# Two-layer encoder trunk on eight cores: the first layer's attention set among the pieces of the projection of q, k and v, and half of its output projection in plain float32

## The chip, the cores and the metric

One Trainium2 chip (trn2), all of its 8 cores, one launch. Nothing passes between the cores. The metric is device time in microseconds of the slowest core. The profile shows one execution on that core.

## The reference, cut to what matters

256 tokens of width 2048 go through two layers, all in float32. In the first, q, k and v come from one 2048 x 6144 projection; 16 heads have two maps of 64 dimensions each, and the second map's softmax is subtracted from the first's.

```python
def diff_attention(h, w_qkv, ...):          # layer 0
    q, k, v = split(h @ w_qkv)
    q = rms_norm(q per 64, q_g) * 64 ** -0.5; k = rms_norm(k per 64, k_g)
    s = q . k + bias(rel_bias), masked to chunks of 64 up to the query's own
    p = softmax(s);  a = p[map 0] - lam_full * p[map 1]
    o = rms_norm(a @ v per head of 128, subln_g) * (1 - lam_init)
    return o @ w_o

def peer(h, w_query, sub_keys, u, v):       # after each attention
    q = h @ w_query; scores against 2 x 128 sub-keys; top 16 of 16 x 16 per head, 8 heads
    a = gelu(u[experts] . h);  return sum (softmax * a) * v[experts]
```

x = x + diff_attention(norm(x)); x = x + peer(norm(x)); then k and v of the second layer, its sliding-window attention with sinks, and peer again.

## The kernel before

Each core computes the tokens that its output rows depend on: a window tile of 128 tokens and, for keys and values alone, a far tile of 128. It finishes 32 tokens of its own in the second layer.

**Projections.** `WEIGHTS` (line 62) lists qkv (12 groups of 512 columns), o0 (4), pq0 (4, the query projection of the first experts) and kv (1). A group is 8 pieces; a piece is 128 rows x 1024 words, that is two steps of 128 along the contraction. Two pieces are a unit of 1 MB. Units come through a ring of 8 in SBUF (`raw`), asked for by SyncE in the order of `RING_ORDER` (line 97), each as soon as the unit eight before it is free (`freed`, line 303). Float32 accuracy comes from splitting: ScalarE rounds a piece to float32r (`split_hi`, line 333, op at L339), VectorE makes the remainder (`split_lo`, L346), and TensorE runs three float32r matmuls for each step and tile (`project_pe`, line 383, L401 to L403): high x high, high x low, low x high. There are three split buffers (`SPLITS`), so ScalarE and VectorE are at most three pieces ahead of TensorE. All groups of qkv, o0, pq0 and kv go this way.

**The order of work** is written out by hand. Each engine runs its own program: a loop over the pieces with a `beside(g, x)` hook that issues the other work of that engine at a fixed piece, before the piece's matmuls on TensorE, behind the piece's split on ScalarE and VectorE. All are joined by counting semaphores.

**qkv.** Groups 0 to 3 are q (window tile only: 6 matmuls a piece), 4 to 7 are k and 8 to 11 are v (both tiles: 12 a piece). A finished q or k group is evacuated with the norm's factor (L1328), squared, averaged, rooted, scaled per 64 columns (`piece_square` to `piece_scale`, lines 475 to 503), turned by TensorE (`piece_turn`, line 508) and copied to qT or kT (`piece_out`, line 527). VectorE computes 32 rows of relative bias; POOL stores them to DRAM (L1138), reads them back skewed into four ring units named "bias" (32 DMAs at L1148), which stand in `RING_ORDER` ahead of o0's, and adds the mask to each (L1151).

**Attention** (lines 545 to 714) follows the last group of v. Per head: scores of both maps (L554) to two banks, bias and least value on VectorE (`least`, L652), Exp on ScalarE (L604), the two maps combined (`combine`, L661 to L663), two transposes (L564), a copy (L614), two products with v (L572), out (L668), square (L620). `own_biases` (L580) picks the core's own rows of bias, once in four heads. After 12 and 16 heads come the sub-norm's mean, root and scale (L685, L597, L691), and quarters of the result are turned (L444) and split (L449, L454) into the operand hT of o0.

**o0 and pq0.** o0 runs group by group. `residual_beside` evacuates each finished group into h (L1346), multiplies by the gain row (L432), turns it and splits it, as quarter of pq0's operand. Beside groups 2 and 3 of pq0, VectorE runs the selection of head 0 (`select_step`), at whose end idx is ready (L991) and POOL asks for the first expert rows (`experts_pool`, L1020). 128 slots of experts (u row, dot product at L1036; v row, scaled sum at L1085 with plain float32 operands), kv, the second layer and 32 more slots follow.

## Time and profile before

| | us |
|---|---|
| median of 3 runs | 1617.87 (1615.26 to 1619.15) |
| the profiled execution's own time | 1617.54 |
| span of its slowest core (core 4) | 1614.8 |
| spans of the eight cores | 1605.5 to 1614.8 |
| PE busy in the span | 1084.0 (67%) |
| DVE busy | 787.0 (49%) |
| ACT busy | 354.3 (22%) |
| POOL busy | 441.4 (27%) |
| mean DMA rate | 302 GB/s |

The span runs from the first to the last instruction of one core, so the execution's own time is a little longer. Times in the rows are from the span's start. PE is TensorE, DVE VectorE, ACT ScalarE, POOL GpSimd. A busy share of the whole span mixes stages with different limits. In a timeline row stand start, duration, engine, line, operation, what is written and read, the count, and in brackets the idle time ahead of it and what ended it. A matmul's duration overlaps with the next one's start; the distance between starts is its cost. A float32 matmul shows as two instructions.

### The profile page before, as it was taken

To read this page: it belongs to the slowest core of one execution; us is meant where nothing else is said; L and a number is where in the kernel's file an instruction comes from. 1 tells how busy PE (TensorE), PEld (TensorE's weight loads), DVE (VectorE), ACT (ScalarE), POOL (GpSimd) and SP (SyncE) were. 2 spreads that over 40 slices of the span, in tenths; PEclk is the share of its full clock that TensorE was granted. 3 is DMA by queue.
4 is the path that set the end of the run, shared out by engine and by line. 5 is a ranking of instruction groups with operands and counts; after the bars stand their busy time and mean duration, and the time that the engine had idled before them with its cause. 6 is when DMAs were issued, how large, how long until landed. Compare 5 with 4: busy or idle time off the path is not lost.

```text
span 1614.8 us, 10468 instructions; the slowest of 8 cores (1605.5 to 1614.8 us)
## 1 busy us (share of the span) xinstructions
PE 1084.0 (67%) x3670; PEld 572.4 (35%) x3670; DVE 787.0 (49%) x1226; ACT 354.3 (22%) x669; POOL 441.4 (27%) x381
## 2 busy tenths in 40 slices
PE   4999996899937576675675766756756856713233
PEld 3688885578713222232232222322322411200000
DVE  4955647788876565533333333333331410273332
ACT  4844432677511111100000000000001320010000
POOL 1000035000234343443443424434330000143341
PEclk9989997988878787887887878878789857555555
DMA  9995563279699999999999999999999599999998
GB/s 288 307 325 184 183 179 108 105 252 329 213 335 340 342 329 340 339 344 334 340 338 340 338 338 340 337 338 337 342 340 326 201 331 343 320 338 343 335 341 292
DMA packets 69075, 487.29 MB, mean 302 GB/s; under 512 B 8288, under 2 KB 8432, under 8 KB 10528
## 3 DMA queue, kind: packets, MB, share of 16 engines
q0 software_dynamic: 48960, 345.79, 63.3%
q1 hardware_dynamic: 20064, 140.85, 26.0%
q8 instruction: 29, 0.48, 0.1%
q14 instruction: 22, 0.18, 0.0%
HBM read 485.56 MB, written 1.05 MB: 301 GB/s over the span
## 4 chain that ended last, share of the span: by engine, by line
DMA 46%; PE 33%; issue 8%; DVE 7%; POOL 3%; ACT 2%; SPq 1%; POOLq 0%; DVEq 0%; ACTq 0%
DMA raw<-in_u,idx 34%; PE ps L1085 13%; PE ps L401 6%; PE ps L402 5%; PE ps L403 5%; DMA raw<-in_v,idx 3%; DMA raw<-in_qkv 3%; DMA raw<-in_pq 3%; POOL raw L1020 3%; DVE wlo L346 2%; DMA raw<-in_bq 2%; PE ps L802 1%; ACT diag L1060 1%; DMA raw<-in_o 1%; ACT whi L339 1%
## 5 line engine op out<-in xcount | busy, mean ns | idle before, releaser
L1085 PE MATMUL ps<-raw,diag 128*128 128x512 f32 (+1 forms) x1280 | 580.1, 738 | 426.6 <-ACT diag L1060 353.2
L1036 DVE CUSTOM_DVE_ANT_0 raw<-raw,xg 128x2048 f32<-128x2048 f32 x160 | 366.8, 2292 | 515.6 <-DMA raw<-in_u,idx 515.6
L1085 PEld LDWEIGHTS ps<-raw,diag 128*128 128x128 f32 (+1 forms) x1280 | 225.7, 203 | 779.5 <-issue 402.4
L1020 POOL DMA_INDIRECT raw<-in_v,idx x160 | 213.2, 1333 | 496.4 <-PE ps L1085 466.8
L346 DVE TENSOR_TENSOR wlo<-raw,whi 128x1024 fp32r<-128x1024 f32 x168 | 222.0, 1330 | 116.3 <-ACT whi L339 115.9
L1020 POOL DMA_INDIRECT raw<-in_u,idx x160 | 181.8, 1136 | 309.0 <-DVE idx L991 230.0
L401 PE MATMUL ps<-whi,hT 128*128 128x512 f32 x464 | 197.0, 424 | 26.7 <-DVE wlo L346 24.7
L339 ACT ACTIVATE whi<-raw 128x1024 fp32r<-128x1024 f32 x168 | 176.8, 1058 | 164.5 <-PE ps L403 156.4
L402 PE MATMUL ps<-wlo,hT 128*128 128x512 f32 x464 | 191.1, 412 | 0.0
L403 PE MATMUL ps<-whi,hT 128*128 128x512 f32 x464 | 190.6, 411 | 0.0
L1060 ACT ACTIVATE diag<-ident,w 128x128 f32<-128x128 f32 x128 | 41.0, 389 | 345.6 <-DVE w L1029 337.5
L401 PEld LDWEIGHTS ps<-whi,hT 128*128 128x128 f32 x464 | 92.9, 200 | 58.3 <-DVE wlo L346 28.2
L1066 ACT ACTIVATE ga<-ua,rstd 128x4 f32<-128x4 f32 x40 | 11.9, 297 | 416.8 <-DVE ua L1036 416.8
L403 PEld LDWEIGHTS ps<-whi,hT 128*128 128x128 f32 x464 | 92.8, 200 | 21.6
L402 PEld LDWEIGHTS ps<-wlo,hT 128*128 128x128 f32 x464 | 93.0, 200 | 18.5
L1148 POOL DMA_DIRECT2D raw<-bias_rows x32 | 16.7, 530 | 152.9 <-DVE wlo L346 152.9
L802 PE MATMUL ps<-raw,pq1T 128*32 128x256 f32 x256 | 27.8, 585 | 10.5 <-DMA raw<-in_pq 9.8
L1153 POOL DMA_DIRECT2D g_row<-in_g_kv x1 | 0.6, 595 | 122.7 <-DVE xg L432 122.7
L802 PE MATMUL ps<-raw,bqT 128*32 128x512 f32 x128 | 21.7, 798 | 11.7 <-DMA raw<-in_bq 11.7
L802 PE MATMUL ps<-raw,o1T 128*32 128x512 f32 x128 | 21.4, 787 | 10.3 <-DMA raw<-in_o 10.3
L444 PE MATMUL ps<-ident,xg 128*128 128x128 f32 x64 | 13.8, 360 | 20.9 <-DVE xg L432 19.8
L1328 DVE TENSOR_SCALAR piece<-ps,rstd 128x512 f32<-128x512 f32 x13 | 9.3, 743 | 31.3 <-PE ps L802 31.3
(201 smaller groups left out, 569.8 us busy)
## 6 DMA issues: line engine op xcount, KB each, us to landing
raw<-in_qkv SPq DMA_DIRECT2D x48, 1024.0 KB, 19.9
raw<-in_o SPq DMA_DIRECT2D x32, 1024.0 KB, 8.6
raw<-in_pq SPq DMA_DIRECT2D x32, 1024.0 KB, 17.5
raw<-in_bq SPq DMA_DIRECT2D x16, 1024.0 KB, 10.8
raw<-bias_rows POOLq DMA_DIRECT2D x32, 128.0 KB, 3.3
raw<-in_kv SPq DMA_DIRECT2D x4, 1024.0 KB, 13.4
raw<-in_u,idx POOLq DMA_INDIRECT x160, 18.6
raw<-in_v,idx POOLq DMA_INDIRECT x160, 17.3
```

The lines of the kernel that those rows point to most:

```text
L339: nc.scalar.activation(whi[:, s % SPLITS, :], piece_raw(name, n), ACT.Copy).then_inc(hi_done, 1)
L346: nc.vector.tensor_tensor(wlo[:, s % SPLITS, :], piece_raw(name, n), whi[:, s % SPLITS, :].bitcast(F32), ALU.subtract).then_inc(lo_done, 1)
L401: nc.tensor.matmul(out, x_hi, w_hi, start=(k == 0), stop=False)
L402: nc.tensor.matmul(out, x_hi, w_lo, start=False, stop=False)
L403: last = nc.tensor.matmul(out, x_lo, w_hi, start=False, stop=(k == KC - 1))
L444: last = nc.tensor.transpose(turned_bank(c)[:, x, :], src[:, k * P:(k + 1) * P], ident[:, :])
L802: last = nc.tensor.matmul(ps[quadrant(g), to, 0:n], operand(k0 + x), rows[:, x, g, :], start=(k0 + x == 0), stop=(k0 + x == KC - 1))
L1020: g.indirect_dma_start(raw[:, unit % RING, :], None, d[kind + str(layer)], bass.IndirectOffsetOnAxis(ap=peers[layer]["idx"][:, k:k + 1], a ...
L1036: nc.vector.tensor_tensor_reduce(out=rows, in0=rows, in1=xg[:, :], scale=1.0, scalar=0.0, op0=ALU.mult, op1=ALU.add, accum_out=b["ua"][:, ...
L1060: nc.scalar.activation(b["diag"][:, x, 0:width], spread, ACT.Copy, scale=b["w"][:, j * G + x:j * G + x + 1]).then_inc(diag_ready, 1)
L1085: last = nc.tensor.matmul(to, peers[layer]["diag"][:, k % G, 0:width], raw[:, unit % RING, q * NB:(q + 1) * NB], start=(k == 0), stop=(k = ...
L1148: g.dma_start(bias(q)[s::SKEW], src).then_inc(bias_in[q], 16)
```

## The change

The groups of qkv come in the order q0 k0 q1 k1 v0 q2 k2 v1 q3 k3 v2 v3, and qT, kT and val hold two, one and two groups instead of all. The 16 heads' steps are laid on slots, one slot per piece, counted through qkv (0 to 95) and o0 (96 to 127): `SCORES` and `WEIGHS` give each head's slot, the other steps follow at fixed distances. The scores of the two maps are issued in successive slots into one bank, each map with a semaphore of its own. o0 goes by row quarters, all four groups in each, into four banks. `PLAIN` names quarters that TensorE takes as float32 straight from the ring, with no splits and one matmul for each step: quarters 0 and 1 of o0, and none of pq0 or another projection. Their operand oT lies in the first half of g_row, so the gain row of the first experts is loaded behind them. Bias blocks have two buffers of their own instead of four ring units; POOL loads and masks blocks 0 and 1 together, and each later one when a buffer is free. xf is asked for ahead of unit 1 instead of unit 4. The host lays out the weight units in the new order.

The core of the diff (the steps of `attend_act` and `attend_dve` are those of before, on slots):

```diff
+QKV = (("q", 0), ("k", 0), ("q", 1), ("k", 1), ("v", 0), ("q", 2), ("k", 2), ("v", 1), ("q", 3), ("k", 3), ("v", 2), ("v", 3))
+QK_GROUPS = tuple(g for g, (kind, _) in enumerate(QKV) if kind != "v")
+V_GROUPS = tuple(g for g, (kind, _) in enumerate(QKV) if kind == "v")
+
+PLAIN = {"qkv": (), "o0": (0, 1), "pq0": (), "kv": ()}
...
-    return [(g, x) for g in range(GROUPS[name]) for x in range(PIECES)]
+    groups = range(GROUPS[name])
+    if name == "o0":
+        return [(g, x) for c in range(QUARTERS) for g in groups for x in (2 * c, 2 * c + 1)]
+    return [(g, x) for g in groups for x in range(PIECES)]
...
+O0_SLOT = len(QKV) * PIECES
+U3_SLOT = O0_SLOT + 3 * PIECES
+SCORES = (28, 32, 36, 40, 44, 49, 54, 59, 68, 73, 78, 83, 92, 95, 98, 101)
+WEIGHS = (44, 46, 48, 51, 68, 70, 72, 74, 92, 94, 96, 98, 103, 106, 109, 112)
+SECOND, LEAST, EXPS, COMBINE, TURN, COPY = 1, 4, 5, 6, 7, 10
+OUT, SQUARE = 3, 4
+SUBLN_MEAN, SUBLN_ROOT, SUBLN_SCALE = 5, 6, 7
+O0_TURNS = (60, 83, 106, 120)
+O0_COPIES = (63, 86, 109, 121)
...
-    if _name == "o0":
-        for _q in range(KVH):
-            _ring("bias", _q)
...
-                return lo_done, PIECE0[name] + 2 * i + 2
+                n = 2 * i + 1
+                if (name, n) in SPLIT_NO:
+                    return lo_done, SPLIT_NO[name, n] + 1
+                return consumed, PIECE0[name] + n + 1
...
-            return raw[:, RING_AT["bias", q] % RING, :].rearrange("p (m t) -> p m t", t=T)
+            return bias_sb[:, q % 2, :, :]
...
+        def project_pe(pe, name, tiles_of, free, operand, beside, plain_of=None):
             for n, (g, x) in enumerate(pieces_order(name)):
-                if beside is not None:
-                    beside(n // PIECES, n % PIECES)
-                n_group = GROUP0[name] + g
-                bank = 2 * (n_group % 2)
-                if x == 0 and n_group >= 2:
-                    pe.wait_ge(evac, n_group - 1)
-                if g == 0 and x % (PIECES // QUARTERS) == 0:
-                    operand(x * QUARTERS // PIECES)
-                s = PIECE0[name] + n
+                beside(n, g, x)
+                bank = first_bank(name, g)
+                if x == 0:
+                    free(g)
+                if x % 2 == 0:
+                    operand(g, x // 2)
+                if plain(name, x):
+                    if x % 2 == 0:
+                        wait_landed(pe, RING_AT[name, n // 2])
+                    rows = piece_raw(name, n)
+                    for y in range(PIECE // NB):
+                        k = x * (PIECE // NB) + y
+                        last = nc.tensor.matmul(ps[:, bank, :], plain_of(k), rows[:, y * NB:(y + 1) * NB],
+                                                start=(k == 0), stop=(k == KC - 1))
+                    last.then_inc(consumed, 1)
+                    continue
+                s = SPLIT_NO[name, n]
...
+            if i == 4:
+                pe.wait_ge(o_done, 4)
+            if i == 5:
+                pe.wait_ge(ht_hi, hi_at(S_O0, 0))
+            if i == 6:
+                pe.wait_ge(o_done, 8)
+            if i == 7:
+                pe.wait_ge(ht_hi, hi_at(S_O0, 1))
...
+            if i < K1 and i % 2 == 0:
+                if t >= 2:
+                    a.wait_ge(scored, 4 * (t - 1))
+                ins = nc.scalar.activation(qT[:, t % 2, :, :], blocks(bank), ACT.Copy, scale=gqk[:, 0:1])
             elif i < K1:
-                b = 4 * (i - 4)
-                nc.scalar.copy(kT[:, b:b + 4, P:2 * P], blocks(bank))
-                ins = nc.scalar.copy(kT[:, b:b + 4, 0:P], blocks(bank + 1))
...
+        SCORE_BANK, PROB_BANK, WEIGH_BANK = 6, 7, 4
...
+        def scores(pe, n, m):
+            t, j = n // 4, n % 4
+            if m == 0 and j == 0:
+                pe.wait_ge(qk_out, 2 * t + 2)
+            if m == 0 and n >= 1:
+                pe.wait_ge(s_min, n)
+            if m == 1:
+                pe.wait_ge(first_scored, n + 1)
+            dims = slice(m * HD, (m + 1) * HD)
+            nc.tensor.matmul(ps[:, SCORE_BANK, m * T:(m + 1) * T], qT[dims, t % 2, j, :], kT[dims, j, :],
+                             start=True, stop=True).then_inc((first_scored, scored)[m], 1)
...
+        def turn(pe, n):
+            pe.wait_ge(a_ready, n + 1)
+            if n == 0:
+                pe.wait_ge(brow_ready, 1)
+            if n >= 1:
+                pe.wait_ge(pt_ready, n)
...
+        def weigh(pe, n):
+            t, j = n // 4, n % 4
+            if j == 0:
+                pe.wait_ge(evac, V_GROUPS[t] + 1)
+                pe.wait_ge(qk_out, (4, 6, 8, 8)[t])
+                if t in (1, 2):
+                    pe.wait_ge(ht_hi, hi_at(S_O0, t - 1))
+            pe.wait_ge(pt_ready, n + 1)
+            if n >= 2:
+                pe.wait_ge(o_done, n - 1)
+            for kt in range(2):
+                last = nc.tensor.matmul(ps[:, WEIGH_BANK + n % 2, 0:P], pt_sb[:, n % 4, kt * P:(kt + 1) * P],
+                                        val[:, t % 2, kt, j * P:(j + 1) * P], start=(kt == 0), stop=(kt == 1))
+            last.then_inc(pv_done, 1)
...
+        def attend_pe(pe, slot):
+            n = at(SCORES, slot - TURN)
+            if n is not None:
+                turn(pe, n)
+            n = at(WEIGHS, slot)
+            if n is not None:
+                weigh(pe, n)
+            n = at(SCORES, slot)
+            if n is not None:
+                scores(pe, n, 0)
+            n = at(SCORES, slot - SECOND)
+            if n is not None:
+                scores(pe, n, 1)
+            c = at(O0_TURNS, slot)
+            if c is not None:
+                turn_pe(pe, S_O0, c, xg)
...
+        def least(v, n):
+            if n == 0:
+                v.wait_ge(brow_stored, 16)
+            if n % 4 == 0:
+                v.wait_ge(bias_ready, n // 4 + 1)
+            v.wait_ge(scored, n + 1)
+            if n >= 2:
...
-                if unit == RING // 2:
+                if unit == 1:
                     sp.dma_start(xf[:, :], d["x_far"]).then_inc(far_in, 16)
...
+            def bias_load(q):
+                if q == 0:
+                    g.wait_ge(turned, QUARTERS * S_O0)
+                    g.wait_ge(sq_ready, QUARTERS * (N_FAR + 1))
+                if q >= 2:
+                    g.wait_ge(own_bias, q - 1)
...
+            bias_load(0)
+            bias_load(1)
+            bias_mask(0)
+            bias_mask(1)
+            for q in range(2, KVH):
+                bias_load(q)
+                bias_mask(q)
+            g.wait_ge(consumed, PIECE0["o0"] + 2 * PIECES)
+            g.dma_start(g_row[:, :], d["g_ffn0"].to_broadcast([P, D])).then_inc(g_in, 16)
...
+            def behind_o0(n):
+
+                if n in (0, 2, 4, 6):
+                    take_group(v, "o0", n // 2, take_residual)
+                if n in (1, 3, 5, 7):
+                    query_gain(n // 2)
...
+            project_pe(pe, "qkv", qkv_tiles, qkv_free, qkv_operand, qkv_beside)
+            project_pe(pe, "o0", window, o0_free, o0_operand, o0_beside, lambda k: oT[:, k, :])
```

## Rows read from the trace of the kernel before

**Rows 1.** The page of the profile: PE clock and DMA share in 40 slices, chain by line.

```profile
PEclk9989997988878787887887878878789857555555
DMA  9995563279699999999999999999999599999998
...
DMA raw<-in_u,idx 34%; PE ps L1085 13%; PE ps L401 6%; PE ps L402 5%; PE ps L403 5%; DMA raw<-in_v,idx 3%; DMA raw<-in_qkv 3%; DMA raw<-in_pq 3%; POOL raw L1020 3%; DVE wlo L346 2%; DMA raw<-in_bq 2%; PE ps L802 1%; ACT diag L1060 1%; DMA raw<-in_o 1%; ACT whi L339 1%
```

**Rows 2.** Busy time by stretch: us, engines' busy time (instructions), granted clock, DMA, GB/s.

```profile
23.46:86.24 62.78, 58.09 (x230) 41.74 (x231) 52.64 (x71) 47.49 (x67) 1.19 (x2) 0.98 1.00 315
88.00:130.00 42.00, 42.00 (x169) 34.58 (x169) 22.93 (x25) 16.25 (x20) 0.00 (x0) 0.87 0.90 312
130.00:250.00 120.00, 120.00 (x533) 96.93 (x532) 67.25 (x63) 51.38 (x56) 20.04 (x33) 1.00 0.55 175
250.90:265.75 14.85, 0.03 (x1) 0.00 (x0) 14.85 (x2) 1.06 (x1) 13.71 (x4) 0.60 0.00 0
289.00:329.00 40.00, 31.37 (x201) 18.77 (x201) 35.04 (x143) 31.33 (x122) 0.00 (x0) 0.96 0.29 106
350.00:387.00 37.00, 36.46 (x145) 30.02 (x143) 32.10 (x33) 26.95 (x32) 0.00 (x0) 0.81 1.00 328
387.00:430.00 43.00, 41.39 (x173) 32.70 (x174) 37.91 (x65) 29.11 (x33) 3.13 (x6) 0.89 0.73 248
430.09:1614.00 1183.91, 704.26 (x2032) 278.57 (x2030) 487.78 (x787) 124.29 (x313) 395.65 (x321) 0.75 0.97 330
```

**Rows 3.** Timeline of POOL: bias rows stored, masks added, first expert row asked for.

```profile
76.46 0.54 POOL L1141 DMA_DIRECT2D g_row<-in_g_ffn  x1 [17.01 <-DMA bias_rows<-brow_sb]
...
246.63 17.98 POOL L1151 TENSOR_TENSOR raw<-raw,pmask 128x2048 f32<-128x2048 f32 x4
...
430.09 1.74 POOL L1020 DMA_INDIRECT raw<-in_u,idx  x1 [39.51 <-DVE idx L991]
```

**Rows 4.** Timeline of PE: projection's end, attention, first matmul of o0, an expert row.

```profile
265.75 0.80 PE L401 MATMUL ps<-whi,hT 128*128 128x512 f32 x1 [14.82 <-DVE wlo L346]
...
287.23 0.40 PE L401 MATMUL ps<-whi,hT 128*128 128x512 f32 x1
...
288.40 0.39 PE L403 MATMUL ps<-whi,hT 128*128 128x512 f32 x1
...
300.51 0.64 PE L580 MATMUL ps<-raw,pick 128*32 128x256 f32 x8
301.08 0.44 PE L564 MATMUL ps<-ident,s_sb 128*128 128x128 f32 x2
301.45 0.70 PE L554 MATMUL ps<-kT,qT 64*128 64x256 f32 x4
302.25 0.71 PE L572 MATMUL ps<-val,pt_sb 128*128 128x128 f32 x4
302.80 0.38 PE L564 MATMUL ps<-ident,s_sb 128*128 128x128 f32 x2
...
328.97 0.76 PE L401 MATMUL ps<-whi,hT 128*128 128x512 f32 x1 [1.59 <-DVE hT L454]
...
568.51 4.46 PE L1085 MATMUL ps<-raw,diag 128*128 128x512 f32 x10
```

**Rows 5.** The chain that ended last, in order of time: the longest early piece.

```profile
10.79 25.88 DMA raw<-in_qkv
```

**Rows 6.** The splits: duration of one in ns, least/median/most, and first and last start.

```profile
L346 DVE TENSOR_TENSOR wlo<-raw,whi x71: 1210/1225/19241, 69.8 to 280.8; 128x1024 fp32r<-128x1024 f32 x71
...
L339 ACT ACTIVATE whi<-raw x160: 1039/1060/1066, 21.0 to 434.7; 128x1024 fp32r<-128x1024 f32 x160
```

**Rows 7.** Timeline of ACT: a table load and the square root behind it.

```profile
37.77 1.28 ACT L424 ACT_TABLE_LOAD   x1
39.07 0.20 ACT L424 ACTIVATE means<-means 128x1 f32<-128x1 f32 x1
```

**Rows 8.** Timeline of DVE: taking a finished group of o0 into the residual.

```profile
385.65 0.68 DVE L1346 TENSOR_TENSOR h<-h,ps 128x512 f32<-128x512 f32 x1
```

More of the change, by code:

```diff
@@ L126 @@
 _ring_experts(1)
+SPLIT_NO, SPLIT_USED = {}, []
+for _name, _ in WEIGHTS:
+    for _n, (_, _x) in enumerate(pieces_order(_name)):
+        if not plain(_name, _x):
+            SPLIT_NO[_name, _n] = len(SPLIT_USED)
+            SPLIT_USED.append(PIECE0[_name] + _n + 1)
 def by_queue(name):
@@ L135 @@
 for _unit, (_name, _) in enumerate(RING_ORDER):
-    _at = _unit % RING, "bias" if _name == "bias" else by_queue(_name)
+    _at = _unit % RING, by_queue(_name)
     _seen[_at] = _seen.get(_at, 0) + 1
@@ new lines, in own_biases @@
+        def own_biases(kvh):
+            for g in range(GROUP // 2):
+                out = ps[g * OWN:(g + 1) * OWN, PROB_BANK, T:2 * T].rearrange("p (m t) -> p m t", m=2)
+                last = nc.tensor.matmul(out, pick[:, 0:OWN], bias(kvh)[:, 2 * g:2 * g + 2, P:T], start=True, stop=True)
+            last.then_inc(own_bias, 1)
+        def attend_pe(pe, slot):
[14 more added lines that the diff above has]
+                turn_pe(pe, S_O0, c, xg)
@@ new lines, in least @@
+        def least(v, n):
[4 more added lines that the diff above has]
+            v.wait_ge(scored, n + 1)
+            if n >= 2:
+                v.wait_ge(p_turned, n - 1)
+            for m in range(2):
+                last = nc.vector.tensor_tensor_reduce(
+                    out=s_sb[:, n % 2, m, :], in0=ps[:, SCORE_BANK, m * T:(m + 1) * T], in1=bias(n // 4)[:, 2 * (n % 4) + m, :], scale=-1.0,
+                    scalar=-LOWEST, op0=ALU.add, op1=ALU.min, accum_out=nmx[:, n % 3, m:m + 1])
+            last.then_inc(s_min, 1)
@@ L1477, in residual_beside @@
[L1477 to L1486 removed]
+                    nc.tensor.matmul(ps[0:MAPS, PROB_BANK, 0:RELS], rel[:, :], buckets[:, :], start=True, stop=True).then_inc(rel_done, 1)
```

675 lines of the change are left out of this document (324 added, 351 removed).

## Prediction, made before the changed kernel was built or run

> **What bounds the kernel now.** I read the page first, then the busy time by stretch, then the timelines at the seams. The chain and the DMA share [rows 1] split the kernel in two. From 430.09 us to the end the DMA engines are busy 0.97 of the time [last of rows 2] and gathers of expert rows lead the chain; 430.09 is where the first expert row is asked for [rows 3]. The diff leaves that part alone, so whatever moves the 430.1 us moves the end by the same amount. Ahead of it TensorE sets the pace. A projection matmul starts every 0.234 us (five intervals from 287.23 to 288.40, [rows 4]), and from 130 to 250 us TensorE never rests [rows 2].
>
> It does rest, or works at something else, in four places. In the four q groups (23.5 to 86.2 us) DMA is at 1.00: the weights come too slowly, and the longest early piece of the chain is a wait for them [rows 2, 5]. At 250.9 POOL adds the mask to the four bias blocks in 17.98 us [rows 3], VectorE's split beside it takes 19.24 us instead of 1.23 [rows 6], and TensorE idles 14.8 us [rows 4]. From 288.6 to 329.0 only attention runs [rows 4]. And where DMA is full and TensorE dense the granted clock is 0.87 or 0.81, where DMA is at 0.55 it is 1.00 [rows 2].
>
> **The change, part by part.** All terms are microseconds at the first expert row.
>
> **1. The attention stretch goes: -40.3** (288.63 to 328.97, [rows 4]).
>
> **2. Its matmuls come into TensorE's own stream.** Now one head takes 0.37 for the two transposes (301.08 to 301.45), 0.64 busy for both scores, which run side by side in two halves of the array (301.45, 0.70 with its tail), and 0.55 to weigh; four heads share 0.57 of own biases [rows 4]. The woven scores are issued one map at a time into one bank, a slot apart, so they no longer overlap. A full float32 matmul (two instructions of 512 columns) costs 0.86: ten instructions in 4.46, less the last one's tail of some 0.16, are 0.43 each [rows 4]. Half the columns: 0.43 a map, 0.86 a head. So (0.37 + 0.86 + 0.55) x 16 + 4 x 0.57 = **+31**. Ends: 27 if the scores cost what they do now, 42 if each of a head's four visits pays 0.17 for the change of operand, a gap as between the score and weigh groups now.
>
> **3. q and k alternate: -11.** The four q groups take 62.8 us [rows 2] for 192 x 0.234 = 44.9 and some 3 of transposes: 15 lost to DMA. A k group uses both tiles, so twice the matmuls for the same bytes, and the queue gets ahead in the second group. What stays is the first group: the fifth unit lands at 36.7 [rows 5] whatever the order, 13.2 after the start at 23.5 against 11.2 of work, and xf, which moves ahead of unit 1, and the far tile's turns needed by group 1 add some 2. Loss 4 in place of 15. Ends: -7 and -13.
>
> **4. Masks in three parts: -8.** Now 14.8 idle and about 2.3 after it, since a dozen matmuls behind it run at the lower level, 1.2 GHz (the grant is 0.60 in the mean of the stall, [rows 2]). The same four additions of 4.5 us remain, two in one go and two alone. Of the present 19.2 TensorE covered 4.4 with pieces already split. By that, 9.0 + 1.2 - 4.4 = 5.8 for the pair, 1.3 for one, and up to 2 for the one near a q group: 9. Ends: all hidden (-17), as now (0). The first bias must be there for head 0: storing its rows took 17.0 [rows 3], then loads and mask some 18, from about 66, so 101; head 0's least comes near 108. That cover is thin. If it is gone, VectorE and with it every split queued behind the wait stands.
>
> **5. Half of o0 in plain float32: +5.** 32 matmuls at 0.86 in place of 32 x 3 x 0.234: 27.5 against 22.5. Ends +3, +8. Sixteen splits on ScalarE and VectorE go, which no one waits for here. That pq0 is "in three passes" is no change: it is so before, and the diff leaves its list of plain quarters empty. It costs and brings nothing.
>
> **6. The q groups become tight: +6.** In a one-tile group TensorE needs 8 x 1.40 = 11.2 and VectorE splits for 8 x 1.23 = 9.8 [rows 6]. The four q groups already hold 52.6 of VectorE [rows 2], 13 each. Attention adds 35.0 / 16 = 2.2 a head [rows 2]; q2 has two heads beside it and the two copies of v0: 15.7 against TensorE's 16 or so, no loss but the coupling's, 1 to 2. q1 has no attention yet but k0's norm over 1024 columns and the constants: about 16 against 12, loses 4. ScalarE: 8 x 1.06 splits, 2 heads x 2.0, k1's copies, one table load: 15. Between two-tile groups (22.5 a group) all this is hidden. Ends: 1 and 14. Table loads grow from 6 to about 21, because Exp and Sqrt now take turns; each costs 1.28, and the square root runs 1.30 after its load began [rows 7]. They lie on ScalarE beside two-tile groups, with 1.7 free in each piece, so I price them at nothing; if that cover were gone it would be 19. The Trainium skill (ScalarE: Activation LUTs, What ACT_TABLE_LOAD costs) puts 2.66 us on a switch, the load and a drain behind it; 15 switches would then be 40 instead of 19. The trace shows no drain between load and use [rows 7], so the sum doesn't hold it.
>
> **7. Both ends of o0: +7.** The last four heads' chain (weigh, out, square, mean, root, scale, turn, split) is due eight pieces after the last weigh; the turn and its two halves stand between pieces 119 and 120: 2. All four groups of o0 now end in the last eight pieces, so four takes (0.68 each, [rows 8]), four gains and four low halves of like size come on top of 16 splits of 1.23: 27.9 against 22.4 + 2 on TensorE; half of the 3.5 was paid before too, and chains of five engines' steps for the first quarter of pq0 add some 3. Together 7; ends 2 and 12.
>
> **8. Clock: -4.** DMA full with TensorE dense lasts some 112 us now (88 to 130, and 350 to about 420, at 0.87 and 0.81, [rows 2]). With DMA even, it is the second group and the 49 us in which the last 16 units load: 75. 37 us x 0.15 = 5.5, of which I take 4. Ends +3, -8.
>
> Sum: -40.3 + 31 - 11 - 8 + 5 + 6 + 7 - 4 = **-14.3**. The profiled execution took 1617.54 (span 1614.8 and 2.7 around it), the median of the runs is 1617.87, 0.3 above: 1603.2, rounded **1603**.
>
> **Rivals.**
> - *The weave eats itself (0.17): 1618.* The three-piece cover between the engines is too short, since VectorE, ScalarE and TensorE each run one fixed order in which every head hands over from engine to engine some eight times. Then most of the 15 extra table loads (19.2) and the masks show up as waits of TensorE for wlo. For it: VectorE at 35.0 and ScalarE at 31.3 in 40 us [rows 2] are hardly less loaded than TensorE. Against: from 130 to 250 both are under 0.6. 1603 + 15 = 1618, with a tail to both sides of no change.
> - *The clock gives way (0.13): slower, 1642.* From 130 to 250 the grant is 1.00 with ScalarE at 0.43, VectorE at 0.56 and DMA at 0.55; woven, all three are busier and TensorE has no rest of 15 or 40 us. If groups 2 to 11 with their attention (260 us of work) get the 0.87 of 88 to 130 [rows 2], that is 260 / 0.87 - 260 = 39: 1642. It decides from a grant of 0.945 in that stretch. Against: DMA stays below 0.8 there, and the low grants stand only beside DMA of 0.9 and more. By the Trainium skill (TensorE: Matmul & The Clock Gate, Part 1), dense matmuls on all cores are to be budgeted at 13/16 of full clock; that would be 61 more. The dense, all-core stretch from 130 to 250 at 1.00 [rows 2] speaks against it, that at 0.81 for it.
> - *It doesn't do what it says (0.05): 1610.* Heads 12 to 15 can't start before the last k is turned, and v3 ends the projection. If those four heads wait as now, 10 of the 40.3 stay, less the 3 to be gained: some 7 more.
>
> **How the numbers follow.** Forecast as summed, 0.65. A measurement here tells 0.3%, 4.9 us, from no change. Terms 2, 4, 6 and 7 have ends of 5 to 11 away from what I took; not all go one way, so the forecast's own range is 1588 to 1617. With the first rival and the edge of the second, 1588 to 1621. Faster: 0.65 and 0.05 of the others, 0.70; same 0.13, mostly the first rival; slower 0.17.
>
> **What would show it.** Right: first expert row asked for near 416, DMA share 0.97 behind it; no stretch without projection matmuls between 23 us and the end of pq0; TensorE idle for wlo below 25 us in all; three dips by masks of about 6, 1 and 2; matmuls of plain o0 at 0.86; grant 0.97 or more from group 2 to group 11. Wrong: idle of TensorE behind wlo spread over all q groups with table loads ahead of it, or a grant of 0.87 in the weave, or VectorE waiting for the first bias.

## The result, and the profile after

The changed kernel takes **1602.31 us** (median of 10 runs, 1594.43 to 1633.02), the kernel before 1616.97 (10 runs in the same session). The ratio is 0.9905 (0.9887 to 0.9922), that is 15.4 us (12.6 to 18.3) less. The profiled execution took 1601.78, with a span of 1599.9 on core 4; the eight spans go from 1587.3 to 1599.9. Two of the ten, 1629.05 and 1633.02, are of a slower state that both kernels show now and then, and all ratios here are of the fast runs alone. In two later sessions, beside the experiments, the same kernel came to 0.9931 (0.9908 to 0.9953) and 0.9940 (0.9913 to 0.9967).

The first lines of the page, to be laid beside [rows 1]:

```profile
PEclk9899999999869788787887887878789867555555
DMA  9985664479699999999999999999999799999998
...
DMA raw<-in_u,idx 35%; PE ps L1165 13%; PE ps L443 5%; PE ps L445 4%; PE ps L444 4%; DMA raw<-in_v,idx 3%; POOL raw L1100 3%; DMA raw<-in_pq 3%; PE ps L431 2%; DMA raw<-in_bq 1%; DMA bias_sb<-bias_rows 1%; PE ps L629 1%; PE ps L882 1%; DMA raw<-in_o 1%; ACT diag L1140 1%
```

The two slices at 3 and 2 tenths of DMA, in which the masks' stall and the attention lay, are gone, and a new name stands in the chain: the loads of the biases.

Busy time by stretch, core 4, in the columns of [rows 2]:

```profile
88.00:130.00 42.00, 39.15 (x155) 29.56 (x153) 25.49 (x35) 18.92 (x27) 9.89 (x4) 0.91 0.75 218
130.00:250.00 120.00, 120.00 (x536) 90.86 (x535) 81.18 (x135) 76.64 (x125) 18.29 (x18) 0.97 0.61 197
305.00:350.00 45.00, 45.00 (x153) 24.34 (x152) 19.41 (x48) 18.83 (x43) 0.59 (x1) 0.97 0.59 199
352.00:387.00 35.00, 31.04 (x131) 23.18 (x131) 31.03 (x40) 24.51 (x33) 3.05 (x6) 0.93 0.98 327
387.00:419.17 32.17, 30.44 (x128) 23.94 (x127) 28.70 (x54) 20.92 (x22) 0.00 (x0) 0.88 0.70 235
419.17:1599.00 1179.83, 701.60 (x2032) 276.06 (x2030) 487.63 (x787) 124.29 (x313) 395.53 (x321) 0.75 0.97 331
```

From 130 to 250 us TensorE is busy throughout with the attention in it, at a grant of 0.97. The last line is the experts' part: 1179.8 long here, 1183.9 before, with DMA at 0.97 both times.

The timeline of POOL (columns as in [rows 3]) has the moment that the prediction was made for, and the new way of the biases:

```profile
68.43 0.64 POOL L1218 DMA_DIRECT2D bias_rows<-brow_sb  x1 [60.61 <-DVE brow_sb L1380]
80.39 8.33 POOL L1231 DMA_DIRECT2D bias_sb<-bias_rows  x16 [11.31 <-DMA bias_rows<-brow_sb]
105.66 4.58 POOL L1235 TENSOR_TENSOR bias_sb<-bias_sb,pmask 128x2048 f32<-128x2048 f32 x1 [16.94 <-DMA bias_sb<-bias_rows]
114.69 4.59 POOL L1235 TENSOR_TENSOR bias_sb<-bias_sb,pmask 128x2048 f32<-128x2048 f32 x1 [4.44 <-DMA bias_sb<-bias_rows]
...
419.17 1.74 POOL L1100 DMA_INDIRECT raw<-in_u,idx  x1 [37.84 <-DVE idx L1071]
```

The first expert row is asked for at 419.17 in core 4, 430.09 before. Read in the same way in all eight cores, its mean is 415.1 against 429.1: **14.0 us earlier**, and what lies behind it is unchanged in the mean (1180.4 and 1181.2). Below, "first row" is this mean, and each experiment is read by it. It is steadier than the time, but not exact: three traces of the changed kernel, from three sessions, give 415.1, 413.1 and 412.2. A difference under 3 us between two sessions tells nothing by itself. The kernel before has a trace beside the first of these three alone.

The rows at 80.39 to 105.66 are the first surprise. The biases' loads, beside the weights with DMA full, landed 16.94 us after the last was issued; the first bias was ready at 110.24, not at 101. This is what it does to VectorE, in its timeline:

```profile
104.11 1.23 DVE L381 TENSOR_TENSOR wlo<-raw,whi 128x1024 fp32r<-128x1024 f32 x1 [1.85 <-ACT whi L374]
110.38 0.42 DVE L742 CUSTOM_DVE_ANT_0 s_sb<-ps,bias_sb 128x256 f32<-128x256 f32 x1 [5.05 <-POOL bias_sb L1235]
...
114.91 4.64 DVE L753 SCALAR_TENSOR_TENSOR s_sb<-s_sb,ratio 128x256 f32<-128x256 f32 x1
119.48 1.21 DVE L381 TENSOR_TENSOR wlo<-raw,whi 128x1024 fp32r<-128x1024 f32 x1
```

VectorE stands for 5.05 us (4.6 to 7.6 in the eight cores here, up to 13.6 in later runs), and its next split starts 7 us after the one before it. At 114.91 a step that takes 0.49 elsewhere takes 4.64, beside the second mask.

TensorE's longest waits from 23 to 419 us in core 4 (in total, how often, the longest):

```profile
PE ps L443 <- DVE wlo L381: 9.5, 11, 4.2
PE ps L629 <- DVE nmx L742: 2.9, 1, 2.9
PE ps L503 <- DVE xg L474: 1.8, 3, 0.6
PE ps L443 <- DVE hT L518: 1.7, 1, 1.7
```

16 us together: the projection and the attention are now TensorE's work almost from end to end. So the price of that work decides. One score map, on TensorE's timeline:

```profile
150.53 0.39 PE L445 MATMUL ps<-whi,hT 128*128 128x512 f32 x1
150.85 0.70 PE L629 MATMUL ps<-kT,qT 64*128 64x256 f32 x2
151.47 0.50 PE L443 MATMUL ps<-whi,hT 128*128 128x512 f32 x1
151.81 0.39 PE L444 MATMUL ps<-wlo,hT 128*128 128x512 f32 x1
```

Without the map, L444 would start 0.47 behind L445; it starts 1.28 behind. One map costs 0.81: 0.62 from its start to the next matmul's, 0.09 before it and 0.11 after. The forecast had 0.43. A visit to weigh costs 0.44 by the same count, one to turn 0.21.

**The account of the projection.** All 960 of its matmuls are in the trace. Where nothing stands between two of them, the sum of (interval less 0.234) is what the projection lost to waits and to the lower clock. Where something else stands between two, the interval less 0.234 is a visit. The loss in core 4, with core 1 in brackets (the other kernels of the table come with the experiments):

| kernel | lost, us | from first to last matmul |
|---|---|---|
| before | 32.8 (32.7) | 264.9 |
| e_order | 32.2 (31.7) | 263.4 |
| e_order_light | 23.9 (24.6) | 255.1 |
| after | 16.6 (12.9) | 280.4 |
| after_again | 9.9 | 281.1 |
| e_early | 9.4 | 268.6 |

So the change took 16 us of loss out of the projection and put 31.6 of visits in, with the waits for a score bank that stand at them; behind it the 40.3 of attention went. Nearly all of the loss that went is the masks' stall: the last group of v lost 17.9 before and loses 0.4 now, in the mean of the eight cores.

The whole way to the first row, in the mean of the eight cores of either trace:

| us | before | after | difference |
|---|---|---|---|
| start of the first projection matmul | 22.5 | 23.4 | +0.9 |
| projection: lost in the q groups | 11.6 | 8.8 | -2.8 |
| projection: lost in the k and v groups | 21.4 | 5.6 | -15.8 |
| projection: visits, more of them now | 7.7 | 39.4 | +31.7 |
| last projection matmul to the first of o0 | 41.1 | 1.4 | -39.7 |
| first matmul of o0 to the first row | 100.5 | 112.1 | +11.6 |

But for rounding the differences add up to the 14.0.

### The profile page after: what moved, and what is told of

The parts are those of the page before. It is cut to its first block, busy times and chain, and to the rows that moved or that the text cites. A ratio compares the mean times of both kernels' runs of the same rounds, so it can differ in the third digit from the quotient of the medians.

```text
span 1599.9 us, 10380 instructions; the slowest of 8 cores (1587.3 to 1599.9 us)
## 1 busy us (share of the span) xinstructions
PE 1088.8 (68%) x3638; PEld 562.6 (35%) x3638; DVE 754.8 (47%) x1212; ACT 359.6 (22%) x671; POOL 442.4 (28%) x381
## 3 DMA queue, kind: packets, MB, share of 16 engines
q0 software_dynamic: 48960, 345.79, 64.3%
## 4 chain that ended last, share of the span: by engine, by line
DMA 45%; PE 33%; issue 12%; DVE 5%; POOL 4%; ACT 2%; POOLq 0%; DVEq 0%; ACTq 0%
DMA raw<-in_u,idx 35%; PE ps L1165 13%; PE ps L443 5%; PE ps L445 4%; PE ps L444 4%; DMA raw<-in_v,idx 3%; POOL raw L1100 3%; DMA raw<-in_pq 3%; PE ps L431 2%; DMA raw<-in_bq 1%; DMA bias_sb<-bias_rows 1%; PE ps L629 1%; PE ps L882 1%; DMA raw<-in_o 1%; ACT diag L1140 1%
## 5 line engine op out<-in xcount | busy, mean ns | idle before, releaser
L381 DVE TENSOR_TENSOR wlo<-raw,whi 128x1024 fp32r<-128x1024 f32 x152 | 188.2, 1242 | 118.7 <-ACT whi L374 117.9
L443 PE MATMUL ps<-whi,hT 128*128 128x512 f32 x432 | 184.9, 428 | 11.3 <-DVE wlo L381 9.5
L374 ACT ACTIVATE whi<-raw 128x1024 fp32r<-128x1024 f32 x152 | 159.8, 1057 | 136.6 <-PE ps L445 128.2
L445 PE MATMUL ps<-whi,hT 128*128 128x512 f32 x432 | 176.3, 408 | 0.0
L444 PE MATMUL ps<-wlo,hT 128*128 128x512 f32 x432 | 175.5, 406 | 0.0
L443 PEld LDWEIGHTS ps<-whi,hT 128*128 128x128 f32 x432 | 86.0, 199 | 43.2 <-issue 17.8
L445 PEld LDWEIGHTS ps<-whi,hT 128*128 128x128 f32 x432 | 85.6, 198 | 19.0
L444 PEld LDWEIGHTS ps<-wlo,hT 128*128 128x128 f32 x432 | 86.2, 200 | 14.8
L1231 POOL DMA_DIRECT2D bias_sb<-bias_rows x32 | 16.6, 529 | 83.1 <-PE ps L663 71.8
L882 PE MATMUL ps<-raw,pq1T 128*32 128x256 f32 x256 | 27.8, 581 | 12.9 <-DMA raw<-in_pq 12.2
L1235 POOL TENSOR_TENSOR bias_sb<-bias_sb,pmask 128x2048 f32<-128x2048 f32 x4 | 19.1, 4786 | 51.4 <-DMA bias_sb<-bias_rows 51.4
L431 PE MATMUL ps<-raw,g_row 128*128 128x512 f32 x64 | 30.3, 612 | 0.0
## 6 DMA issues: line engine op xcount, KB each, us to landing
raw<-in_bq SPq DMA_DIRECT2D x16, 1024.0 KB, 11.2
bias_sb<-bias_rows POOLq DMA_DIRECT2D x32, 128.0 KB, 11.2
```

Of the source, the lines that this page charges most:

```text
L374: nc.scalar.activation(whi[:, s % SPLITS, :], piece_raw(name, n), ACT.Copy).then_inc(hi_done, 1)
L381: nc.vector.tensor_tensor(wlo[:, s % SPLITS, :], piece_raw(name, n), whi[:, s % SPLITS, :].bitcast(F32), ALU.subtract).then_inc(lo_done, 1)
L431: last = nc.tensor.matmul(ps[:, bank, :], plain_of(k), rows[:, y * NB:(y + 1) * NB], start=(k == 0), stop=(k == KC - 1))
L443: nc.tensor.matmul(out, x_hi, w_hi, start=(k == 0), stop=False)
L444: nc.tensor.matmul(out, x_hi, w_lo, start=False, stop=False)
L445: last = nc.tensor.matmul(out, x_lo, w_hi, start=False, stop=(k == KC - 1))
```

## The experiments

Twelve runs were made in four sessions, each session on one chip, timed against the kernel before. Ratios are to the kernel before in the same session.

**The mark.** The changed kernel twice more, beside the others.

> The changed kernel once more, as the mark for the three beside it: 0.990 of the kernel before, first expert row at 415 us in the mean of the eight cores (429.1 before). The theory: the whole gain of 14 to 15 us stands ahead of the first expert row. A rival, that part of it comes from the expert stretch: then that stretch is shorter by 3 us or more in the mean of the cores.

> The changed kernel once more, as the mark beside which the three kernels of this call are read on the same chip: a ratio of 0.991 to 0.993 to the kernel before, the first expert row asked for at 413 to 415 us in the mean of the cores, and VectorE held for the first bias by 4 to 14 us in each core.

0.9931 (0.9908 to 0.9953) and 0.9940 (0.9913 to 0.9967); first row 413.1 and 412.2. The experiments of the first two sessions are compared with the one on their own chip: e_order, e_noload and e_onemap with 413.1, e_early, e_nomask and e_split with 412.2. The other four ran on two further chips without a mark.

The 429.1 of the kernel before is from the earlier session and doesn't compare closely with these. Behind the attention e_order runs the program of the kernel before, and takes 97.3 us there where the kernel before took 100.5. TensorE's grant from 335 to 425 us is 0.86 to 0.94 in the eight cores of the one and 1.00 in those of the other; in the changed kernel it is 0.89 to 0.94 in the first session and 0.98 to 1.00 in the two marks. So some 3 us of a difference to 429.1 are the session's.

**e_order: q and k by turns**, put into the kernel before, with the far tile's work moved ahead as the first k group then needs it. Its order is q0 k0 q1 k1 q2 k2 q3 k3 and then v. That is not quite the order of the changed kernel, in which q2 and q3 stand behind groups of v.

```diff
-qkv_tiles = lambda g: (WINDOW_TILE,) if g < 4 else (WINDOW_TILE, FAR_TILE)
+qkv_tiles = lambda g: (WINDOW_TILE,) if g < 8 and g % 2 == 0 else (WINDOW_TILE, FAR_TILE)
-                if unit == RING // 2:
+                if unit == 1:
...
-"qkv": as_units(x["a_w_qkv"][0])
+"qkv": in_qkv_order(as_units(x["a_w_qkv"][0]))
```

> The kernel before with one part of the change: q and k groups alternate (q0 k0 q1 k1 ... then v), the far tile early, attention still behind v. Theory: the queue gets ahead in the second group, so 11 us less than before (7 to 13), 1606 to 1610 where the kernel before has 1617, and the first q1 group runs at VectorE's pace. Rival: the wait for weights only moves into the k groups, or the lower grant beside full DMA eats it: within 3 us of the kernel before.

1.0017 (1.0 to 1.0034): no gain, the rival. The first row is at 426.1, but of these 3.0 us 3.2 stand behind the attention and are the session's. The first table above says why nothing is gained: the loss of the projection did not fall (32.8, 32.2). Each of the three later q groups takes 16.5 us from take to take. The mask's stall is as before (14.83).

**e_order_light** cuts the head norm of the k groups, which lies in the q group behind, down to one column of each head on both engines (the rest of that norm is left out).

```diff
+            if i < K1 and i % 2 == 1:
+                sq, src = (w.rearrange("p (g e) -> p g e", e=HD)[:, :, 0:1] for w in (sq, src))
             nc.scalar.activation(sq, src, ACT.Square).then_inc(psq_ready, 1)
```

and the same for the sum and for the scaling.

> The kernel before with q and k in turns (as e_order), where the head norm of the four k groups squares, sums and scales one column of each head instead of all (the rest of that norm is left out of the output). It takes some 2 us from ScalarE and 2.3 from VectorE in each q group behind a k group. Theory: a q group between two k groups takes 16.5 us and not 12 because the splits queue behind that norm and the takes on VectorE and ScalarE, so that the wait for the weights which the new order gives up is replaced by a wait for these two. Then the three later q groups take 12.5 to 14.5 us each and the first expert row comes 6 to 11 us before e_order's 426. Rival: DMA still holds the splits there (its share is 0.9 to 1.0): the q groups stay at 16 or more, and the first expert row within 2 us of 426.

0.9942 (0.992 to 0.9964), first row 416.9: 9.2 before e_order. VectorE's timeline in one q group, core 4 of both, e_order first, then e_order_light:

```profile
146.57 1.40 DVE L1330 TENSOR_SCALAR piece<-ps,rstd 128x512 f32<-128x512 f32 x2
...
150.04 1.23 DVE L346 TENSOR_TENSOR wlo<-raw,whi 128x1024 fp32r<-128x1024 f32 x1 [0.94 <-ACT whi L339]
151.19 1.21 DVE L486 TENSOR_REDUCE psums<-squares 128x16 f32<-128x1024 f32 x1
...
155.26 1.23 DVE L505 TENSOR_TENSOR piece<-piece,prstd 128x1024 f32<-128x1024 f32 x1
...
161.94 1.22 DVE L346 TENSOR_TENSOR wlo<-raw,whi 128x1024 fp32r<-128x1024 f32 x1 [2.04 <-ACT whi L339]
163.08 0.74 DVE L1330 TENSOR_SCALAR piece<-ps,rstd 128x512 f32<-128x512 f32 x1
```

```profile
138.67 1.40 DVE L1337 TENSOR_SCALAR piece<-ps,rstd 128x512 f32<-128x512 f32 x2
...
142.47 0.17 DVE L491 TENSOR_REDUCE psums<-squares 128x16 f32<-128x16 f32 x1
...
145.51 0.19 DVE L512 TENSOR_TENSOR piece<-piece,prstd 128x16 f32<-128x16 f32 x1
...
152.28 0.74 DVE L1337 TENSOR_SCALAR piece<-ps,rstd 128x512 f32<-128x512 f32 x1
```

16.5 us against 13.6, and 14.3 and 13.6 in the other two: 8 of the 9.2. A q group behind a k group is held up by that group's norm on ScalarE and VectorE. What each q group lost between its matmuls, mean of the eight cores:

| kernel | q0 | q1 | q2 | q3 |
|---|---|---|---|---|
| before | 4.1 | 2.4 | 2.8 | 2.3 |
| e_order | 4.8 | 3.8 | 3.5 | 3.5 |
| e_order_light | 4.4 | 1.5 | 0.6 | 0.5 |
| after | 4.0 | 3.8 | 0.6 | 0.4 |

The changed kernel's q2 and q3, behind groups of v, lose as little as those of e_order_light with the norm gone. So the queue did get ahead as forecast, and only q1 pays for a norm in front of it. No run has the light norm in the old order.

**e_onemap** leaves out the second map's scores on TensorE (the first's are read twice).

```diff
             if m == 1:
-                pe.wait_ge(first_scored, n + 1)
+                return
```

> The changed kernel without the scores of the second map (the first map's stand for both, so that half of the scores is left out), all else the same. Theory: TensorE sets the pace through the weave and a map alone costs 0.43, so 16 x 0.43 = 6.9 us less than the changed kernel (5 to 8). Rival: the weave is paced by VectorE and ScalarE, under 2 us less. If the change of operand at each visit costs more than the columns: over 9 us less.

0.9868 (0.984 to 0.9896), first row 400.5: 12.6 before the mark on its chip, 0.79 a map. The 0.81 of the timeline is the price, not 0.43.

**e_noload**: copies in place of the square roots of the first layer's head norms and attention norm, which leaves the roots out. ScalarE then has 4 table loads ahead of the first row, the changed kernel 22.

```diff
-nc.scalar.activation(osum[:, four(t)], osum[:, four(t)], ACT.Sqrt).then_inc(oroot_ready, 1)
+nc.scalar.activation(osum[:, four(t)], osum[:, four(t)], ACT.Copy).then_inc(oroot_ready, 1)
```

> The changed kernel with the square roots of the head norms and of the sub-norm replaced by a copy (that part of the computation is changed), so that Exp and Sqrt no longer take turns on ScalarE: about 19 table loads fewer. Theory: they lay beside TensorE's work, 0 to 2 us less than the changed kernel. Rival: the loads are on the path in the tight groups and in the chain of the last four heads, 5 to 19 us less.

0.9948 (0.9926 to 0.9971), first row 409.5, 3.6 before the mark; the time itself doesn't show it (the mark has 0.9931). That would be 0.20 for each of 18 loads, of 1.28. But in this run VectorE's wait for the first bias is 2.7 us shorter as well (7.3 against 10.0 in the mean of the cores), though the bias rows were stored at the same time (63.9 and 64.3). Whether the loads have to do with that stays open, so their price is 3.6 at most: mostly hidden.

**e_early**: the relative key values, and with them the biases' store and loads, earlier. 9 us were meant; the store came 14 earlier than in the mark (49.8 and 64.0 in the mean of the cores).

```diff
-                if g == 2 and x == 0:
+                if g == 1 and x == 3:
                     pe.wait_ge(consts, 16 * N_CONST)
+                    pe.wait_ge(ht_lo, lo_at(S_FAR, 3))
...
-                if g == 2 and x == 1:
+                if g == 1 and x == 4:
                     constants()
```

> The relative key values are worked out and the biases stored and loaded some 9 us earlier (at the far tile's third unit instead of in the next group), nothing else. Theory: what stays of the time ahead of the experts is mainly VectorE's wait for the first bias (4.6 to 13.6 us by core), with every split queued behind it. Then that wait falls to under 2 us in every core and the first expert row comes 4 to 9 us earlier (0.994 to 0.998 of the changed kernel). Rival: the waits of TensorE are those of q groups that are tight by work; then the bias wait goes, and the time stays within 2 us, as the work is done later either way. Second rival: the landing of the bias is set by the queue of weights, not by when it is issued; then the wait shrinks by less than half.

**0.9864 (0.9834 to 0.9893)**, some 22 us less than the kernel before in that session; first row 403.4, 8.8 before the mark's 412.2. This version beats both kernels (the mark's interval is 0.9913 to 0.9967). POOL's timeline, core 4:

```profile
62.69 8.33 POOL L1231 DMA_DIRECT2D bias_sb<-bias_rows  x16 [13.50 <-DMA bias_rows<-brow_sb]
86.12 4.94 POOL L1235 TENSOR_TENSOR bias_sb<-bias_sb,pmask 128x2048 f32<-128x2048 f32 x1 [15.10 <-DMA bias_sb<-bias_rows]
101.46 4.87 POOL L1235 TENSOR_TENSOR bias_sb<-bias_sb,pmask 128x2048 f32<-128x2048 f32 x1 [10.40 <-DMA bias_sb<-bias_rows]
```

The loads still take 15 us to land, but VectorE waits 0.0 for the bias in each of the eight cores, where the mark's waits 6.7 to 12.3. The first rival (the q groups are tight by work anyway) and the second (the landing is set by the weights' queue) fall. Part of the 8.8 is the clock. The stretch of the wait in core 4, the mark first, then e_early, in the columns of [rows 2]:

```profile
88.00:130.00 42.00, 35.72 (x141) 26.24 (x141) 23.72 (x35) 17.12 (x25) 9.09 (x2) 0.92 0.70 215
88.00:130.00 42.00, 42.00 (x179) 31.34 (x178) 30.28 (x42) 22.92 (x34) 7.94 (x2) 1.00 0.78 259
```

The grant there is 0.84 to 0.96 in the mark's eight cores and 1.00 in all eight of e_early. So the low grant goes with TensorE's idle time behind VectorE, and leaves with it.

**e_nomask and e_early_nomask**: POOL adds one column of the mask only and leaves the rest of it out, once in the changed kernel and once in e_early.

```diff
-nc.gpsimd.tensor_tensor(bias(q), bias(q), pmask[:, :].unsqueeze(1).to_broadcast([P, n, T]), ALU.add)
+nc.gpsimd.tensor_tensor(bias(q)[:, :, 0:1], bias(q)[:, :, 0:1], pmask[:, 0:1].unsqueeze(1).to_broadcast([P, n, 1]), ALU.add)
```

> POOL adds the mask to one column of each bias only (the rest of the mask is left out of the output), so the four additions of 4.5 to 5.4 us beside VectorE's work shrink to well under 1 us; the biases still land as late. Theory (my forecast put 9 us on the masks' stalls of TensorE): the first expert row 7 to 9 us earlier, of which 4.6 is that the first bias is ready without its addition, and the split or combine behind the second mask no longer takes 4.6. Rival: TensorE's lead of split pieces covers the masks that stand alone, and only the first pair counts: 4 to 5 us.

> e_early (bias 9 us earlier), and POOL adds the mask to one column of each bias only (the rest of the mask is left out of the output). With the bias on time, what is left of e_nomask's 5.3 us is what the masks themselves still cost TensorE. Theory: the masks stand beside two-tile groups whose split pieces cover them, the 5.3 us were the wait for the first bias alone: first expert row within 1.5 us of e_early's 403.4. Rival (my forecast's 9 us less nothing): the pair and the two single masks still stop TensorE, 3 to 6 us earlier than e_early.

0.9876 (0.9853 to 0.9899), first row 406.9, 5.3 before the mark; and 0.9860 (0.9839 to 0.9882), 403.0, only 0.4 before e_early, which ran on another chip. With the bias on time the four masks cost TensorE nothing that can be read. So the 5.3 was nearly all that the first bias came earlier by its own addition.

**e_split**: the first half of o0 in three passes again, its 16 splits given back.

```diff
-PLAIN = {"qkv": (), "o0": (0, 1), "pq0": (), "kv": ()}
+PLAIN = {"qkv": (), "o0": (), "pq0": (), "kv": ()}
...
+                        if name == "o0" and k // 4 in ROWED:
+                            x_hi, x_lo = oT_hi[:, k, :], oT_lo[:, k, :]
```

> The first half of o0 goes in three passes as the second half does, its 16 splits given back to ScalarE and VectorE; nothing else. My forecast priced the plain float32 half at 5 us (32 pieces at 0.86 against 0.70). If TensorE sets the pace there, the first expert row comes 4 to 6 us earlier. Rival: the end of o0 is tight for VectorE and ScalarE (27.9 us of work in the last eight pieces by my count against 24 to 27 on TensorE), and the splits given back cost more than the passes save: 0 to 4 us later.

0.9940 (0.9917 to 0.9963), first row 413.1 against 412.2: no gain, where 4 to 6 us were expected. From 305 to 350 us in its core 4:

```profile
305.00:350.00 45.00, 40.01 (x177) 30.14 (x176) 34.99 (x59) 32.86 (x52) 0.59 (x1) 0.93 0.75 245
```

In the changed kernel TensorE is busy for all 45.0 of this stretch with VectorE at 19.4; here VectorE is at 35.0 and TensorE idles 5. What the passes save, the splits take.

**e_early_ln**: e_early with the inverse root as exp(-0.5 ln x), to do without table changes.

```diff
-nc.scalar.activation(osum[:, four(t)], osum[:, four(t)], ACT.Sqrt).then_inc(oroot_ready, 1)
+inverse_root_act(a, osum[:, four(t)], oroot_ready)
...
+            nc.scalar.activation(x, x, ACT.Ln).then_inc(log_done, 1)
+            logs.append(x)
+            a.wait_ge(log_done, len(logs))
+            nc.scalar.activation(x, x, ACT.Exp, scale=-0.5).then_inc(done, 1)
```

> e_early, and the inverse roots of the head norms and of the attention's norm come from ScalarE's logarithm and exponential (exp of minus half the logarithm) instead of its square root and VectorE's reciprocal, so that no table has to change between them and the softmax's exponential, if the two functions lie in one table. The table loads ahead of the experts fall from 21 or so to a few. Theory: by e_noload the loads cost 3.6 us at the first expert row (expected there), so 400 here against e_early's 403.4, and 0.984 of the kernel before. Rival: with the bias on time ScalarE has slack enough to hide the loads: within 1 us. Second rival: the logarithm and the exponential are given separate tables; then the loads grow to some 35, and the time grows by 3 to 6 us.

0.9914 (0.989 to 0.9938), first row 408.7: 5.3 *later* than e_early. Groups of table loads on ScalarE, 23 to 405 us, the changed kernel first (L548 and L711 are roots, L687 is the softmax's exponential), then this one (L548 is the logarithm, L551 the exponential):

```profile
L687 ACT ACT_TABLE_LOAD x9 | 11.5, 1283 | 0.2
L548 ACT ACT_TABLE_LOAD x6 | 7.7, 1283 | 0.1
L711 ACT ACT_TABLE_LOAD x4 | 5.1, 1283 | 0.1
```

```profile
L548 ACT ACT_TABLE_LOAD x12 | 15.4, 1283 | 0.2
L551 ACT ACT_TABLE_LOAD x12 | 15.4, 1283 | 0.2
```

28 loads instead of 21 (with four at single places in this one, two in the other), and one more step on ScalarE at each of twelve places: the second rival. The Trainium skill (ScalarE: Activation LUTs, Table sets: the hidden batching unit) names one set that holds both functions, so that one load would do. As this kernel was built, each of the twelve logarithms and each exponential behind it had a load of its own; the measurement decides.

**e_early_one_visit**: e_early with both maps in one visit, still one after the other.

```diff
-SECOND, LEAST, EXPS, COMBINE, TURN, COPY = 1, 4, 5, 6, 7, 10
+SECOND, LEAST, EXPS, COMBINE, TURN, COPY = 0, 4, 5, 6, 7, 10
```

> e_early, with the second map's scores straight behind the first map's in the same visit instead of one slot later; the second still waits for the end of the first, as both write one bank. Two maps cost TensorE 1.63 us a head in two visits. If the price is that of entering and leaving the half array (about 0.2 a visit), one visit saves up to 0.2 x 16 = 3 us: first expert row near 400. Rival: the price is the map itself at half the array plus the end of its pipeline; the wait for the first map's end, which the slot between them hid, costs as much as the visit saved: within 1.5 us of 403.4, or up to 3 later if that wait is 0.4 or more.

0.9878 (0.9855 to 0.9901), first row 402.8 against 403.4. TensorE's timeline, both maps as one row:

```profile
114.55 0.39 PE L445 MATMUL ps<-whi,hT 128*128 128x512 f32 x1
114.86 1.45 PE L629 MATMUL ps<-kT,qT 64*128 64x256 f32 x4
116.24 0.50 PE L443 MATMUL ps<-whi,hT 128*128 128x512 f32 x1
116.58 0.40 PE L444 MATMUL ps<-wlo,hT 128*128 128x512 f32 x1
```

2.03 from L445 to L444 less 0.47 is 1.56, against 2 x 0.81. It is the map run alone that costs, not the visit. What of it is due to the half array and what to its 256 columns no run separates.

## Why the prediction was right, and where not

Forecast 1603, measured 1602.31; forecast for the first row -14.3, measured -14.0 in the mean of the cores. The rest of the kernel is unchanged, as said. But the sum stands on terms that erred to both sides, so that it came out so close is in part luck. (The 1603 starts from the profiled execution; from the median it would be 1603.6.)

- **Term 1** (-40.3) holds: from the projection's last matmul to o0's first it is 1.4 us now, 41.1 before. Apart from that the longest gap between two starts of its matmuls is 2.7 to 7.0 us by core, at the first bias in all cores but one.
- **Term 2** (+31) was too small: by the prices of single visits, 16 x (2 x 0.81 + 0.44 + 0.21) and 4 x 0.72 for the own biases (turn with them 0.93) are +39, inside the ends (27 to 42), but what was charged was not the change of operand. Added singly the prices are a little high: in e_early, where no bias is waited for, the visits of the projection come to 28 more than before, the prices to 31. The step that failed is "Half the columns: 0.43 a map". The 0.70 for the four instructions of both maps [rows 4] was already the time of one map: side by side in two halves the second was free, and alone it costs the same again. The Trainium skill (TensorE: Matmul & The Clock Gate, Part 3) says that matmuls which fill part of the array can run side by side in it; the rows agree, 0.70 for four instructions before and 0.70 for two after. e_onemap (12.6) shows the price.
- **Terms 3 and 6** (-11 and +6) have the mechanism right and a size wrong. The q groups lost 11.6 us in the mean of the cores and lose 8.8 now: -2.8, not -5. The new order did what was said, and the three losses foreseen for it are there: "Loss 4" for the first group is 4.0, the 4 of q1 is 3.8, and "the coupling's, 1 to 2" of the rest is 1.0. The step that failed is "The four q groups take 62.8 us". The stretch in [rows 2] ends at 86.24, where the turn of a finished q group stands within k0, and k0 begins at 83.37. TensorE's timeline of the kernel before:

```profile
83.37 0.47 PE L401 MATMUL ps<-whi,hT 128*128 128x512 f32 x1 [0.33 <-DVE wlo L346]
...
86.24 0.60 PE L518 MATMUL ps<-ident,piece 128*128 128x128 f32 x4
```

  The q groups took 59.9 and lost 11.2 of it in core 4, so "15 lost to DMA" was never there to be won. e_order shows what the same idea costs when every q group stands behind a k group: 3.8, 3.5 and 3.5, and no gain at all.
- **Term 4** (-8) is about right as a sum, for other reasons. The masks cost nothing now (e_early_nomask, 0.4), so all 17 came back; the "thin" cover of the first bias broke and took 8.8 (e_early), lower clock included. The prediction named this wait as what would show it wrong, with 101 for the bias and 108 for head 0's least: VectorE was there at 105.3, the bias at 110.2. The step that failed is "then loads and mask some 18": they took 29.9 (80.39 to 110.24), as the loads shared DMA with the weights. The dips of 6, 1 and 2 by masks are not in the trace.
- **Term 5** (+5): the plain matmuls do take 0.86 (they start 0.43 apart on TensorE's timeline), but giving them back is worth nothing (e_split, 0.9 the other way), since the splits come back too. The step that failed is "which no one waits for here".
- **Table loads**, priced at nothing, are 22 ahead of the first row (about 21 said) and cost 3.6 at most (e_noload). For the 2.66 a switch of the Trainium skill (ScalarE: Activation LUTs, What ACT_TABLE_LOAD costs) there is no sign: a load takes 1.28, the root starts 1.30 behind its start [rows 7], and at most 0.20 of it shows at the first row. The idle for wlo is 9.5 (below 25, as said).
- **Term 7** (+7) was not there. From o0's first matmul to the first row it is 11.6 us longer. The five maps, six weighs, four turns and one own bias that lie there are 8.3 by their prices, and the plain matmuls 5: 13.3 already. So both ends of o0 and the clock of that stretch come to some -2 together; which of them, no run tells.
- **Term 8** (-4). Its reason, which the second rival puts as low grants "only beside DMA of 0.9 and more", doesn't hold. [rows 2] has 0.89 beside DMA of 0.73, and the changed kernel 0.88 beside 0.70. From 88 to 130 the grant rose from 0.87 to 0.91 in core 4 (0.89 to 1.00 in the eight); in e_early, where the wait for the first bias is gone, it is 1.00 in all eight. From 62 to 305, which is about group 2 to group 11, it is 0.96 in core 4, just under the 0.97 that was asked for.

The rivals: *the weave eats itself* didn't come, though its mechanism is there in small (tables at most 3.6, first bias 8.8). *The clock gives way* didn't come: attention in the stream hardly lowers the grant, 0.97 to 1.00 from 130 to 250 in the eight cores where it was 0.99 to 1.00, and 1.00 in both marks. The 13/16 of the Trainium skill (TensorE: Matmul & The Clock Gate, Part 1) for dense work on all cores doesn't hold in this stretch; the rows have 0.97 and 1.00. On the forecast's 260 us it would have been 60 more, not 61.

## What to carry to other kernels

A resource that a wait names before a change (here DMA) is only the last of several; before the wait is sold as a gain, add up what each other engine has to do in the same stretch in the *new* order, norms and takes of the group ahead included. Behind a k group its norm took the place of DMA (3.5 us a group), behind a v group nothing did (0.5). And a part of a change is tested by its own order: e_order alone would have made the reordering look worthless. When work from a stage of its own is woven into a stream, price it as it will run there: what ran side by side with its twin runs alone. And the first hand-over of a woven stage decides: ask when its first input is ready, with DMA as full as it is there, and start it earlier; this edit of three lines was worth 8.8 us at the first row, more than half of what the whole change was.

## What the runs showed of the hardware

- A score map (64 x 256, float32, two instructions) alone in half of the array holds TensorE for 0.62 us, and 0.2 more to enter and leave. With its tail it is 0.70, as long as two maps side by side were.
- A wait can cost clock on top of time: in the same stretch and on the same chip the grant is 0.84 to 0.96 where TensorE idles for the first bias, with DMA at 0.70 in core 4, and 1.00 where it doesn't, with DMA at 0.78.
- Small loads beside a full queue of weights: 16 loads of 128 KB landed 17.7 us after their issue in the median, the last ones 15.1 and 16.9 behind it; the store ahead of them took 11.3 and 13.5.
- Beside POOL's addition of the mask, a VectorE step with both inputs in SBUF takes as long as that addition: 4.64 for 0.49, and 19.24 for 1.23 before [rows 6]. The Trainium skill (SBUF — State Buffer, Who interferes with whom) says that such a VectorE instruction contends with a GpSimd instruction that reads SBUF; the rows agree.
